# Convolution norm stage: phase rows moved to channels by 32x32 matmuls in place of DMAs

### What is the reference?

```python
h = x @ w_in
q, k, v, z_sb, c_val, c_gate, z_cv, g_sb, g_cv = jnp.split(h, SPLIT_POINTS, axis=-1)
o_sb = _stick_breaking_attention(...)
y_sb = (o_sb * jax.nn.silu(z_sb)) @ w_sb_proj
u = c_val * jax.nn.sigmoid(c_gate)
u = _causal_depthwise_conv(u, conv_w, conv_b)
u = jax.nn.silu(_layer_norm(u, conv_ln_g, conv_ln_b))
y_cv = (u * jax.nn.silu(z_cv)) @ w_cv_proj
merged = jax.nn.sigmoid(g_sb) * y_sb + jax.nn.sigmoid(g_cv) * y_cv
return _layer_norm(DEEPNORM_ALPHA * x + merged @ w_out, ln_g, ln_b)
```

### What was edited?

The DMAs into `vN` go. For each chunk TensorE makes 16 matmuls with a 32x32 piece of the identity, one for each group and phase, each 512 columns wide; they write the chunk into the four PSUM banks of `lg`, channels on partitions and phases side by side. VectorE's product reads them there. The gate GEMMs had six PSUM banks and now have three; the mean stays in its PSUM bank and is read there by the subtraction; its square is taken on ScalarE in place of GpSimd. Buffers: `tn` 6 to 7, `vP` 4 to 8, gate buffers 2 to 4. VectorE does four subtractions and then the four products of the chunk before. SyncE still loads the gates and vectors of the next stage.

```diff
-LAG_P = 10
+LAG_P = 8
+NVP = 8
+NSZ = 4
+NTN = 7
...
+        lgA = E(nc.psum_tensor("lg", [128, 2048], F32))
+        lg = [lgA[:, i * 1024:(i + 1) * 1024] for i in range(2)]
...
-        PZ = PP[0:4] + [po[2][:, :], po[3][:, :]]
+        PZ = [po[2][:, :], po[3][:, :], po[1][:, :]]
+        pmean = po[0][:, :]
...
# sp_prog
-                for g in range(NG):
-                    c, g4 = g // 4, g % 4
-                    e.wait_ge(s_z2, s * NG + g + 1)
-                    if g4 == 0 and c >= 2:
-                        e.wait_ge(s_z5, s * 32 + 4 * (c - 1))
-                    for a in range(NPH):
-                        e.dma_start(out=vN[c % 2][g4 * 32:(g4 + 1) * 32, a * NTAU:(a + 1) * NTAU],
-                                    in_=vP[g % 4][a * 32:(a + 1) * 32, :]).then_inc(s_vw[g % 4], 16)
-                    if g4 == 3 and c < 5:
+                for c in range(7):
+                    e.wait_ge(s_z0, s * NG + 4 * c + 4)
+                    if c < 5:
                         e.dma_start(out=gt3[c], in_=gs_d[0, :, c]).then_inc(s_gt[c], 16)
...
# pool_prog
-                e.wait_ge(s_mean, s + 1)
-                e.tensor_tensor(out=rstdP, in0=meanP, in1=meanP, op=ALU.mult).then_inc(s_m2, 1)
...
# pe_prog
                 for j, (c, t4) in enumerate(PAIRS):
                     wz = w_wait(e, w0 + 40 + c)
-                    if j >= 6:
-                        bank_wait(e, (s, "zz") + PAIRS[j - 6])
-                    pe_gemm(e, (s, "zz", c, t4), PZ[j % 6], wz, hT3, t4)
+                    if j == 2:
+                        e.wait_ge(s_var, s + 1)
+                    if j >= 3:
+                        bank_wait(e, (s, "zz") + PAIRS[j - 3])
+                    pe_gemm(e, (s, "zz", c, t4), PZ[j % 3], wz, hT3, t4)
+                    if t4 == 2:
+                        e.wait_ge(s_z2, s * NG + 4 * c + 4)
+                        if c >= 1:
+                            e.wait_ge(s_z5, s * 32 + 4 * c)
+                        for g4 in range(4):
+                            for a in range(NPH):
+                                rows = slice(32 * a, 32 * (a + 1))
+                                ins = e.matmul(out=lgA[32 * g4:32 * (g4 + 1), a * NTAU:(a + 1) * NTAU], lhsT=identb[rows, rows],
+                                               rhs=vP[(4 * c + g4) % NVP][rows, :], start=True, stop=True,
+                                               tile_position=(32 * a, 32 * g4))
+                        ins.then_inc(s_pm, 1)
...
# act_prog
+                e.wait_ge(s_sum, 2 * s + 1)
+                e.activation(out=rstdP, in_=pmean, func=AF.Square).then_inc(s_m2, 1)
...
-                    if 0 <= k - LAG_P + 1 < 32:
-                        i = k - LAG_P + 1
+                    if 0 <= k - LAG_P + 2 < 32:
+                        i = k - LAG_P + 2
                         c, t4 = PAIRS[i]
                         e.wait_ge(s_acc, ACC[s, "zz", c, t4])
-                        if i >= 2:
-                            e.wait_ge(s_z5, s * 32 + i - 1)
-                        e.activation(out=sg[i % 2][:, :], in_=PZ[i % 6], func=AF.Silu).then_inc(s_evA, 1)
+                        if i >= NSZ:
+                            e.wait_ge(s_z5, s * 32 + i - NSZ + 1)
+                        e.activation(out=sz[i % NSZ], in_=PZ[i % 3], func=AF.Silu).then_inc(s_evA, 1)
...
# dve_prog
+                for cb in range(NCH + 1):
+                    for k in range(4 * cb, 4 * cb + 4):
+                        if k < NG:
+                            if k >= NTN:
+                                e.wait_ge(s_z2, s * NG + k - NTN + 1)
+                            e.tensor_tensor(out=tn[k % NTN], in0=ucP[k], in1=pmean, op=ALU.subtract).then_inc(s_z0, 1)
+                    if cb >= 1:
+                        c = cb - 1
+                        e.wait_ge(s_pm, s * NCH + c + 1)
+                        for t4 in range(4):
+                            i = 4 * c + t4
+                            e.wait_ge(s_evA, EVA[s, "zz", c, t4])
+                            e.tensor_tensor(out=pT3[:, c, t4 * 512:(t4 + 1) * 512].rearrange("p (t a) -> p t a", a=NPH),
+                                            in0=free_ap(lgA[:, :], t4 * 128, [[1, 128], [NTAU, NPH]]),
+                                            in1=sz[i % NSZ].rearrange("p (t a) -> p t a", a=NPH),
+                                            op=ALU.mult).then_inc(s_z5, 1)
```

More of the change, by code:

```diff
@@ L261, in uview @@
             return U[:, off // 2: off // 2 + 2 * nelem].bitcast(F32)
-        lg = [E(nc.psum_tensor("lg%d" % i, [128, 1024], F32)) for i in range(2)]
+        lgA = E(nc.psum_tensor("lg", [128, 2048], F32))
+        lg = [lgA[:, i * 1024:(i + 1) * 1024] for i in range(2)]
         po = [E(nc.psum_tensor("po%d" % i, [128, 512], F32)) for i in range(4)]
@@ L306, in build_program @@
         qsum = R2[:, 15360:16384].bitcast(F32)
[L307 to L311, removed]
+        rstdP = uview(65536, NTAU, F32)
+        tn = [uview(67584 + i * 2048, NTAU, F32) for i in range(NTN)]
+        vP = [uview(81920 + i * 1024, NTAU, BF16) for i in range(NVP)]
+        sz = [t[:, :] for t in sg] + [uview(90112 + i * 2048, 512, F32) for i in range(2)]
         wbig = [(R2[:, i * 4096:(i + 1) * 4096] if i < 4 else hT[:, (i - 4) * 4096:(i - 3) * 4096]).rearrange("p (k n) -> p k n", k=NCH)
@@ L366, in build_program @@
         s_qs = sem("s_qs")
-        s_vw = [sem("s_vw%d" % i) for i in range(4)]
+        s_pm = sem("s_pm")
         s_sum = sem("s_sum")
-        s_mean = sem("s_mean")
         s_m2 = sem("s_m2")
@@ L480, in sp_prog @@
                 barrier(e, bk + 3)
-                for g in range(NG):
-                    c, g4 = g // 4, g % 4
-                    e.wait_ge(s_z2, s * NG + g + 1)
-                    if g4 == 0 and c >= 2:
-                        e.wait_ge(s_z5, s * 32 + 4 * (c - 1))
-                    for a in range(NPH):
-                        e.dma_start(out=vN[c % 2][g4 * 32:(g4 + 1) * 32, a * NTAU:(a + 1) * NTAU],
-                                    in_=vP[g % 4][a * 32:(a + 1) * 32, :]).then_inc(s_vw[g % 4], 16)
-                    if g4 == 3 and c < 5:
+                for c in range(7):
+                    e.wait_ge(s_z0, s * NG + 4 * c + 4)
+                    if c < 5:
                         e.dma_start(out=gt3[c], in_=gs_d[0, :, c]).then_inc(s_gt[c], 16)
-                    elif g4 == 3 and c < 7:
+                    else:
                         e.dma_start(out=hole[c], in_=(ln_post_g, ln_post_b)[c - 5].partition_broadcast(128)).then_inc(s_gb, 16)
@@ L610, in pool_prog @@
                     e.wait_ge(s_rs6, s + 1)
-                    e.tensor_tensor(out=tn[g % 6], in0=tn[g % 6], in1=rstdP, op=ALU.mult).then_inc(s_z1, 1)
+                    e.tensor_tensor(out=tn[g % NTN], in0=tn[g % NTN], in1=rstdP, op=ALU.mult).then_inc(s_z1, 1)
                     if g == 2:
@@ L789, in pe_prog @@
                 e.wait_ge(s_ys, NG * (s + 1))
-                e.matmul(out=PP[4], lhsT=bones[:, :], rhs=ysum, start=True, stop=True).then_inc(s_sum, 1)
+                e.matmul(out=pmean, lhsT=bones[:, :], rhs=ysum, start=True, stop=True).then_inc(s_sum, 1)
                 e.wait_ge(s_qs, NG * (s + 1))
@@ L955, in act_prog @@
                         e.wait_ge(s_z1, s * NG + g + 1)
-                        if g >= 4:
-                            e.wait_ge(s_vw[g % 4], 64 * (s * NCH + g // 4))
-                        e.activation(out=vP[g % 4], in_=tn[g % 6], func=AF.Silu, bias=cvec[:, 2 * NG + g:2 * NG + g + 1],
+                        if g >= NVP:
+                            e.wait_ge(s_pm, s * NCH + g // 4 - 1)
+                        e.activation(out=vP[g % NVP], in_=tn[g % NTN], func=AF.Silu, bias=cvec[:, 2 * NG + g:2 * NG + g + 1],
                                      scale=cvec[:, NG + g:NG + g + 1]).then_inc(s_z2, 1)
-                    if 0 <= k - LAG_P + 1 < 32:
-                        i = k - LAG_P + 1
+                    if 0 <= k - LAG_P + 2 < 32:
+                        i = k - LAG_P + 2
                         c, t4 = PAIRS[i]
                         e.wait_ge(s_acc, ACC[s, "zz", c, t4])
-                        if i >= 2:
-                            e.wait_ge(s_z5, s * 32 + i - 1)
-                        e.activation(out=sg[i % 2][:, :], in_=PZ[i % 6], func=AF.Silu).then_inc(s_evA, 1)
+                        if i >= NSZ:
+                            e.wait_ge(s_z5, s * 32 + i - NSZ + 1)
+                        e.activation(out=sz[i % NSZ], in_=PZ[i % 3], func=AF.Silu).then_inc(s_evA, 1)
                 barrier(e, bk + 4)
@@ L1084, in dve_prog @@
                 barrier(e, bk + 3)
-                e.wait_ge(s_sum, 2 * s + 1)
-                e.tensor_copy(out=meanP, in_=PP[4]).then_inc(s_mean, 1)
                 e.wait_ge(s_sum, 2 * s + 2)
```

### What does the profiler show before the change?

The page is one execution under the profiler, slowest core; times in us unless marked ns, Lnnn a source line. Parts: engine busy times, 40 slices in busy tenths (PEclk is TensorE's granted clock), DMA queues, the critical chain, the costliest instruction groups (busy, mean ns, idle before and its releaser), DMA issues.

```text
span 2653.7 us, 40645 instructions; the slowest of 8 cores (2625.2 to 2653.7 us)
## 1 busy us (share of the span) xinstructions
PE 2036.1 (77%) x11720; PEld 949.9 (36%) x11720; DVE 1959.7 (74%) x1344; ACT 1203.3 (45%) x1707; POOL 1858.2 (70%) x1385
## 2 busy tenths in 40 slices
PE   4977777767776997669939777777687769955896
PEld 4433333333333443224414333333333334422342
DVE  3668988888985544847874888988798945556588
ACT  1755555645653323412236655555556613333122
POOL 1558887879875557637854788888799837674477
PEclk9998988988988998789969888888889989979998
DMA  5558997889885533564574679887989844445663
GB/s 115 110 80 144 153 150 119 141 147 148 131 154 107 96 72 64 118 192 146 172 187 79 108 126 171 145 139 120 145 147 153 167 82 88 93 75 108 193 190 120
DMA packets 764732, 344.69 MB, mean 130 GB/s; under 512 B 683076, under 2 KB 724036, under 8 KB 764518
## 3 DMA queue, kind: packets, MB, share of 16 engines
q1 hardware_dynamic: 621286, 258.18, 46.2%
q0 software_dynamic: 124800, 50.34, 17.0%
q10 hardware_dynamic: 18432, 33.56, 4.2%
HBM read 182.59 MB, written 58.72 MB: 91 GB/s over the span
## 4 chain that ended last, share of the span: by engine, by line
PE 47%; DMA 12%; issue 10%; DVE 9%; SPq 8%; ACT 6%; POOL 5%; POOLq 2%; DVEq 0%; ACTq 0%
PE po L645 13%; PE lg L645 11%; DMA R<-U 9%; DVE U L1056 7%; PE po L688 4%; PE lg L810 4%; SPq L467 4%; SPq L487 4%; PE po L754 4%; PE po L827 3%; POOL U L575 3%; ACT U L903 3%; PE lg L718 3%; PE po L784 2%; PE lg L784 2%
## 5 line engine op out<-in xcount | busy, mean ns | idle before, releaser
L1056 DVE TENSOR_TENSOR_SCAN U<-U,po 128x1536 f32<-128x1536 f32 (+15 forms) x512 | 1189.7, 2398 | 195.4 <-ACT U L903 195.3
L575 POOL TENSOR_TENSOR U<-U 128x1536 bf16<-128x1536 f32 (+15 forms) x512 | 1015.4, 1998 | 181.7 <-DVE U L1056 138.8
L903 ACT ACTIVATE U<-lg 128x1024 f32<-128x1024 f32 (+3 forms) x640 | 545.1, 900 | 41.9 <-PE lg L724 21.3
L645 PE MATMUL po<-hT,wsA 128*128 128x512 bf16 x1824 | 470.4, 411 | 20.8 <-ACT sg L966 15.7
L754 PE MATMUL po<-R 128*64 128x256 bf16 (+1 forms) x2304 | 181.5, 314 | 218.6 <-DMA R<-U 199.1
L645 PE MATMUL lg<-hT,wsA 128*128 128x512 bf16 x1248 | 294.1, 394 | 59.3 <-ACT sg L966 51.0
L718 PE MATMUL lg<-U 64*128 64x512 bf16 (+3 forms) x1280 | 224.4, 374 | 145.1 <-ACT U L903 141.7
L645 PEld LDWEIGHTS po<-hT,wsA 128*128 128x128 bf16 x1824 | 177.0, 104 | 258.0 <-issue 98.2
L645 PE MATMUL po<-hT,U 128*128 128x512 bf16 x1024 | 259.7, 403 | 0.0
L754 PEld LDWEIGHTS po<-R 128*64 128x64 bf16 x2304 | 150.1, 128 | 246.2 <-issue 244.6
L645 PEld LDWEIGHTS lg<-hT,wsA 128*128 128x128 bf16 x1248 | 124.8, 101 | 225.2 <-issue 92.7
(11 more groups left out here) (108 smaller groups left out, 2602.8 us busy)
## 6 DMA issues: line engine op xcount, KB each, us to landing
U<-x SPq DMA_DIRECT2D x64, 512.0 KB, 7.1
U<-gates SPq DMA_DIRECT2D x64, 512.0 KB, 4.2
wsA<-w_in POOLq DMA_DIRECT2D x96, 256.0 KB, 6.5
gates<-sg ACTq DMA_DIRECT2D x64, 256.0 KB, 3.5
gates<-R ACTq DMA_DIRECT2D x64, 256.0 KB, 3.6
y<-U SPq DMA_DIRECT2D x32, 512.0 KB, 5.5
U<-w_in POOLq DMA_DIRECT2D x8, 1024.0 KB, 10.8
R<-U SPq DMA_TRANSPOSE x512, 4.1
```

What stands on the lines that cost most here:

```text
L575: e.tensor_tensor(out=wb[2 * n + hh], in0=PiX[n][:, hh, 0:L], in1=PiX[n][:, hh, 1:L + 1], op=ALU.subtract).then_inc(s_sub, 1)
L645: ins = e.matmul(out=acc, lhsT=wt[:, kc, :], rhs=rhs3[:, kc, t4 * 512:(t4 + 1) * 512], start=(kc == 0), stop=(kc == NCH - 1))
L903: e.activation(out=PiX[n][:, :, 1 + p_ * 512: 1 + p_ * 512 + m], in_=lg[nqk % 2][:, :].rearrange("p (h k) -> p h k", h=2)[:, :, 0:m], func ...
L1056: e.tensor_tensor_scan(out=PiX[n][:, hh, 1:L + 1], data0=PiX[n][:, hh, 1:L + 1], data1=zb, initial=1.0, op0=ALU.mult, op1=ALU.max).then_in ...
```

### How long did it take before?

| profiled execution before | value |
|---|---|
| its own time (span of the slowest core) | 2653.7 us |
| spans of the eight cores | 2625.2 to 2653.7 us |
| PE / PEld busy | 77% / 36% |
| DVE / ACT / POOL busy | 74% / 45% / 70% |
| chain that ended last | PE 47%, DMA 12%, issue 10%, DVE 9%, SPq 8% |
| stage from its first GEMM tile to the end of the barrier, first sequence | 1047.9 to 1163.7 us |

### Faster or slower?

The edit saved 1.5% of the run time.

The changed kernel took 2612.79, 2614.09 and 2616.21 us; a fourth run, at 2688.29 us, and two of the four runs of the kernel before fell into the chip's slower state and are left out, here and in every comparison below. The ratio to the kernel before is 0.9851, 95% interval [0.9834, 0.9868]: faster by 1.5%, within the range forecast (2602 to 2652 us; 2626 as the likeliest). The profiled execution after took 2612.79 us, its span 2611.3 us.

The account below looks back on a forecast made before the run. SyncE's DMA issuing was taken to bound the norm stage before, TensorE at about 9 us a chunk after; about 17 us off each of two stages, 34 in all, gave 2626 us, range 2602 to 2652.

Parts of the forecast that it names:

- SyncE's issuing sets the pace: Norm stage before the change: 128 DMAs a stage, about 0.6 us an issue, about 77 us, set the pace.
- the stage would be 17 us shorter: Each of two norm stages: last GEMM ends near 1130 us in place of 1147, about 17 us less.
- GpSimd's drain behind it: After the norm stage's last GEMM: GpSimd's drain following its weight loads still holds the barrier 15.48 us.
- a chunk takes 9 us: Norm stage after the change: TensorE needs 8 to 10.8 us a chunk, VectorE 7 us; 9 us was taken.
- 1 to 3.6 us of small matmuls: TensorE, each chunk: 16 small matmuls cost at most 3.6 us one after the other, less if they overlap.
- the subtraction would come near 675 ns: VectorE's subtraction in the norm stage: reading the mean in PSUM, it falls from 1482 ns to near 675 ns.
- GpSimd's product would fall towards 1038 ns: GpSimd's product in the norm stage: falls from 1611 ns towards its lone 1038 ns.
- VectorE's product from PSUM takes 1.07 us: VectorE's product in the norm stage: reading its rows from PSUM, it takes 1.07 us.
- TensorE might run at its lower clock level through all chunks: Counter-case, norm stage: 20.7 us of PE work a chunk in line, GEMMs end near 1220 us, kernel about 2800 us.
- TensorE was busy about seven tenths of the time before: Norm stage before the change: TensorE busy only about seven tenths of the time, clock between 0.60 and 1.00.

### Why was the prediction right in its size, and where a step was wrong?

The main cause, shown: in the norm stage before, SyncE issued 128 small DMAs at 0.61 us each, one behind the other, and with a short wait of SyncE in each chunk they paced the stage at 11.69 us a chunk. Without them a chunk takes 8.93 us, and two stages of eight chunks give 2 x 8 x 2.76 = 44 us by the pace; from the mean matmul to the end of the barrier the traces show 38.7 us less in the two stages, and the ratio 0.9851 [0.9834, 0.9868] is about 40 us. With the row moves put back on DMAs in the changed kernel the ratio was 0.9951 [0.9914, 0.9987], but VectorE's product then reads its rows from SBUF too, 1.02 us in place of 0.69, so not all of that loss need be the issuing's. With the mean in PSUM alone, and the DMAs in place, it was 1.0012 [0.9969, 1.0055].

- That SyncE's issuing sets the pace: right. Twice the issues with the same bytes made the kernel 133 us longer. In the changed kernel with the DMAs put back, moving one issue in four to ScalarE shortened a chunk from 10.72 to 9.68 us, with the same DMAs and bytes. The Trainium skill, page "DMA: Bandwidth & Descriptors", section "Issuing engines are not separate DMA queues", says that a second issuing engine saves only the sequencer's time. The trace agrees, with 1.04 us a chunk saved; here that time was the limit.
- That the stage would be 17 us shorter: the last GEMM was put 17 us earlier, and counted from the mean matmul it ended 20 us earlier (81.5 in place of 101.6 us). GpSimd's drain behind it stayed as forecast, 16.2 us in place of 15.5.
- That a chunk takes 9 us: right as a number, 8.93, wrong in its reason. The forecast took the pace from TensorE, four GEMM tiles and 1 to 3.6 us of small matmuls, 8 to 10.8 us. Measured, the sixteen small matmuls take 0.43 us, TensorE is busy 7.6 of 9 us, and it waits about 1.3 us a chunk for an accumulator, a PSUM bank for the gate. The loop that comes round in 8.93 us goes from VectorE's subtraction through GpSimd's product, ScalarE's SiLU and the gate's SiLU behind it, to VectorE's products and back. In four of the eight chunks GpSimd's issue of a weight load, 0.94 us, lies in it too; in the chunk after them, which has no load, the same stretch was 0.94 us shorter. With the mean back in SBUF, and TensorE's work unchanged, the chunk went from 8.93 to 10.01 us and the ratio from 0.9851 to 0.9904. So the number was right by luck: the small matmuls were put too dear, the engines' loop was left out, and the two errors nearly cancel.
- That the subtraction would come near 675 ns: 678, right. That GpSimd's product would fall towards 1038 ns: it stopped at 1269; the 1038 ns were those of a product of a tile with itself, not of two tiles. That VectorE's product from PSUM takes 1.07 us: it took 0.69, so that VectorE was busy 5.2 us a chunk and not 7. The 1.07 us are those of another product of the kernel before, `c_val` times the gate in the convolution stage (median 1068 ns), which reads both operands with a stride of four.
- That TensorE might run at its lower clock level through all chunks, and the kernel come to 2800 us: it did so only at the stage's start. After a stretch with 1.0 us of work in the 10 us from 1050 us on, the granted clock was 0.50, the lower level (1.2 GHz), from 1060 to 1065 us, and 0.71 on average from 1060 to 1070. From 1070 to 1120 us it was 1.00, with TensorE busy 86 to 99% of each window.
- That TensorE was busy about seven tenths of the time before: right over the stage, 69.1 of the 100 us from 1047 us on; the two windows of 10 us quoted for it show 6.2 and 6.3 us.

What stays open: the changed kernel with the DMAs put back is 0.5% faster than the kernel before, a chunk 10.72 in place of 11.69 us, with SyncE's wait for the products gone. Which of the order, the buffers and the three accumulators did that was not tried one by one; the mean's place alone did nothing. Nor was it tried what the stage gains when another engine issues GpSimd's weight loads.

### What carries over to other kernels?

When the chain of waits is a row of DMA issues of one engine, count them: the number of issues times the length of one is a floor of the stage. Here it was the same for 32 KB and for 16 KB an issue (0.61 and 0.63 us), and speeding up the engines beside it gained nothing until the issues were gone. Then the same speed-up is worth its time: the mean in PSUM gave nothing before and 0.5% after. Price the new pace by the loop through all engines and their buffers, with the DMA issues that an engine of the loop makes, and not by the busiest engine's sum alone, even where the two numbers lie close.

### What did the runs show of the hardware?

- Sixteen matmuls of 32x32 by 512 columns, each on its own rows and columns of the array, took 0.43 us together, about two of the gate's 512-column matmuls at a granted clock of 1.00 (22 in 4.91 us, so 0.22 each); one behind the other they would have taken about 3.6 us, an estimate from 16 x 0.22. The Trainium skill, page "TensorEngine Tiling (Array Packing)", section "Tiling Modes", says that the array splits into 16 independent 32x32 tiles which can work at the same time; the trace agrees.
- A subtraction with both operands in SBUF took 1482 to 1521 ns on average beside GpSimd's product, and 676 to 678 with one operand in PSUM; GpSimd's product went from 1430 to 1611 ns down to 1269 to 1356. The Trainium skill, page "SBUF — State Buffer", section "SBUF: two separate sides", says that VectorE with two SBUF inputs and GpSimd exclude each other at a shared port. The direction agrees. How long one is held up differs much: single subtractions of the kernel before took 628 to 3485 ns.
- VectorE's product took 0.69 us when its strided operand was float32 over four PSUM banks, and about 1.02 us when it was bfloat16 rows in SBUF, with the gate operand in SBUF (1019 ns at the least, 1087 on average) and with it in PSUM (1024 on average) alike. So a second SBUF operand is not what costs these 0.33 us; whether the strided read from SBUF or the type does was not tried. Nor does an operand in PSUM make every product fast: that of `c_val` and its gate, float32 from PSUM and both operands read with a stride of four, took 1068 ns (median, kernel before).
